# A decoder layer on eight cores: the first part's steps in another order, one down panel in plain fp32, the last half panels' high parts ahead of silu

## The chip, the cores and the metric

The kernel runs on the 8 cores of one Trainium2 chip. Every core computes 64 of the 512 rows of the output; nothing is exchanged between cores. The time is the device time of the slowest core in microseconds. A core has TensorE (matmul and its weight load), VectorE, ScalarE, GpSimd and SyncE, each with its own queue that it works off in order; SyncE here only issues transfers, which run on 16 DMA engines.

## The reference

One layer of a hybrid decoder, in fp32:

```
xn   = rmsnorm(x);  proj = xn @ w_in      # -> b, c, h, q, k, v, indexer (qi, ki, wi), qm, 3 gates
y_a  = (b * causal_dwconv3(c * h)) @ w_a_out
y_b  = (top-128 selection by the indexer, softmax attention of 8 heads with ALiBi) @ w_b_out
y_m  = (4-head cross attention into 256 memory tokens) @ w_m_out
x    = x + (sum_i sigmoid(g_i) * y_i) @ w_o
up   = causal_dwconv3(rmsnorm(x) @ w_up);  gate, val = split(up)
out  = x + (silu(gate) * val) @ w_down
```

x is (1, 512, 1024), the memory 256 tokens, the feed-forward width 2816 (22 tiles of 128). Keys and values are needed for all 512 tokens on each core, everything else for the core's 64 rows and 4 rows ahead of them (the halo of the convolutions), 68 in all.

## The kernel before

**Panels.** All weights come in 76 panels of up to 1 MB, in one fixed order (`plan`, L72): k, qi, q, v, qm, gy, km, vm, c, h, b, the gates, then wa, wy, wm twice, wo four times, and for each of the 11 pairs j of feed-forward tiles two up panels (gate half, value half) and, four pairs behind, a down panel. The down panels 0 to 9 hold two tiles of w_down each (panels 52 to 73 of the list), down 10 and 11 one tile each (half panels, 74 and 75). SyncE loads the panels in order into ten raw buffers; before a load it waits until the buffer's last panel has been used up.

**Two ways to multiply.** For most panels ScalarE copies the raw fp32 panel into a rounded high part (`whi`, L839, the step "split", two pieces) and VectorE subtracts it for the low part (`wlo`, L1040, "split low", two pieces). TensorE then does three fast products (high with high, high with low, low with high; L1181 to L1183). There are four pairs of such buffers, and a split waits until the panel four splits before it was used. Panels for which `whole` (L67) is true are multiplied in plain fp32 out of the raw buffer, without any split: the first halves of up (L1233), and gy 0, gy 1, c 0, c 1 (`own_rows_whole`, L1221 to L1226, two records to a matmul). In the down product the hidden activations stand in `hl` as high part (64 columns, L875, "hidden high") and low part (64 columns, L1167, "hidden low"); one matmul with high and low side by side is made with each part of the weights (L1482, L1483), and the halves are added at the very end (L1173, L1175).

**One list of steps.** `plan` writes out a list of steps. Every engine goes through the same list and issues what is its own of each step, so the list sets the order in each queue: a step that waits holds up what the same engine has behind it. `later(n, step)` puts a step behind the n-th product from then on. With the product of panel p the split of panel p + 3 is issued ahead of it, high and low.

**The first part.** The k panels are multiplied for four token blocks. A chain (square, sum, GpSimd power, "chain norm" at L1053, transpose on TensorE "turn", copy with gain on ScalarE, kT at L753) normalises and turns the keys. The indexer's key goes through L911 (VectorE), L716 (ScalarE) and L913; its queries are turned and copied by L765 (ScalarE) and L943 (VectorE) into q_stack; then "idx" steps (L1410, L850, L1073) sum the scores, "causal" (L1062 to L1065) masks them, and 16 "topk" rounds (L1081, L1082) run on VectorE between other steps. The two transpose banks alternate, so a transpose waits until the one before the last was read.

**The projections of the branches.** wa, wy, wm (L926, L930 on VectorE) fill merged; "turn mg" transposes each half, L781 (ScalarE) and L953 (VectorE) make its high and low part, and wo waits for both.

**The tail.** For the last pair (10) silu comes one product behind the last up product; the splits of the half panels 74 and 75 stand behind it.

## Time and profile before

| | |
|---|---|
| time, median of 3 runs | 324.68 us (323.03 to 327.32) |
| the profiled execution | 322.43 us; span of its slowest core (5) 320.6 us |
| spans of the cores | 317.2 to 320.6 us, mean granted clock 0.979 to 0.991 |
| busy: TensorE | 297.9 us, 93% |
| busy: VectorE | 263.1 us, 82% |
| busy: ScalarE | 193.0 us, 60% |
| busy: GpSimd | 28.6 us, 9% |
| read from HBM | 84.70 MB, mean 265 GB/s |
| chain that ended last | VectorE 40%, TensorE 37%, DMA 10%, ScalarE 6% of the span |

The span goes from the first to the last instruction of a core; the time of the execution has 1.8 us more around it. Busy time is a share over stages with different limits. TensorE's busy time holds matmuls whose ends are modelled and overlap, so that the sum of their durations is more than the time in which they ran.

### The profile page before, as it was taken

The numbers are of one execution on the slowest core, as the hardware profiler recorded it, in microseconds if no ns is written. First come the engines' busy times: TensorE is split into PE (matmuls) and PEld (weight loads), VectorE is DVE, ScalarE is ACT, GpSimd is POOL, SyncE is SP. The second block draws the span as 40 slices with busy tenths as digits, with TensorE's granted clock in tenths as the row PEclk, the third lists the DMA queues.
The fourth block names the chain that finished last, engine by engine and source line by source line (L and its number), as shares of the span: only waits on it lengthen the run. The fifth ranks groups of instructions, "written<-read, shape, count | busy, mean of one in ns | idle before, by whom it ended". The sixth has DMA issues, their size and how long they took to land.

```text
span 320.6 us, 5386 instructions; the slowest of 8 cores (317.2 to 320.6 us)
## 1 busy us (share of the span) xinstructions
PE 297.9 (93%) x2030; PEld 235.0 (73%) x2030; DVE 263.1 (82%) x475; ACT 193.0 (60%) x322; POOL 28.6 (9%) x38
## 2 busy tenths in 40 slices
PE   8699799799999989999999999889999999999944
PEld 8699775699848985455566756546999899999822
DVE  1574886986599999898997779995577999999983
ACT  3667867972385147476589787552645566666621
POOL 2004481060010110000000000000000000000001
PEclk9999799999999999999999999999999999999997
DMA  6999999770249914999698999999989999999401
GB/s 107 326 329 322 342 299 312 296 264 0 60 155 314 311 81 112 312 329 324 245 358 289 307 323 315 336 338 355 328 300 352 323 327 331 345 333 346 160 0 34
DMA packets 13273, 85.30 MB, mean 266 GB/s; under 512 B 1532, under 2 KB 1660, under 8 KB 3904
## 3 DMA queue, kind: packets, MB, share of 16 engines
q1 hardware_dynamic: 12760, 83.83, 79.0%
q0 software_dynamic: 272, 1.05, 1.0%
q8 instruction: 16, 0.26, 0.3%
q10 hardware_dynamic: 216, 0.09, 0.1%
q14 instruction: 9, 0.07, 0.1%
HBM read 84.70 MB, written 0.26 MB: 265 GB/s over the span
## 4 chain that ended last, share of the span: by engine, by line
DVE 40%; PE 37%; DMA 10%; ACT 6%; issue 5%; SPq 1%; POOL 0%; ACTq 0%; DVEq 0%
DVE wlo L1040 21%; PE bank L1181 9%; PE bank L1182 8%; PE bank L1183 8%; DMA x_feat<-x_features 5%; DMA raw<-panel 4%; DVE taps L1145 3%; ACT whi L839 3%; DVE conv L1154 3%; PE bank L1423 3%; PE bank L1226 2%; PE bank L1205 2%; DVE work L1082 2%; PE bank L1444 2%; DVE taps L1140 1%
## 5 line engine op out<-in xcount | busy, mean ns | idle before, releaser
L1040 DVE TENSOR_TENSOR wlo<-raw,whi 128x1024 fp32r<-128x1024 f32 (+2 forms) x119 | 136.6, 1190 | 16.2 <-ACT whi L839 15.7
L839 ACT ACTIVATE whi<-raw 128x1024 fp32r<-128x1024 f32 (+2 forms) x120 | 116.4, 1022 | 8.2 <-DMA raw<-panel 4.7
L1233 PE MATMUL bank<-x_t,raw 128*128 128x66 f32 x352 | 54.2, 251 | 0.9 <-DVE x_t L967 0.6
L1233 PEld LDWEIGHTS bank<-x_t,raw 128*128 128x128 f32 x352 | 51.5, 190 | 1.2 <-DVE x_t L967 0.7
L1181 PE MATMUL bank<-whi,xn_hi 128*128 128x256 f32 x128 | 37.1, 290 | 2.8 <-DVE wlo L1031 1.5
L1182 PE MATMUL bank<-whi,xn_lo 128*128 128x256 f32 x128 | 36.7, 287 | 0.0
L1183 PE MATMUL bank<-wlo,xn_hi 128*128 128x256 f32 x128 | 36.6, 286 | 0.0
L1181 PE MATMUL bank<-whi,xo_hi 128*68 128x512 f32 (+2 forms) x96 | 35.0, 369 | 0.0
L1182 PE MATMUL bank<-whi,xo_lo 128*68 128x512 f32 (+2 forms) x96 | 33.9, 357 | 0.0
L1183 PE MATMUL bank<-wlo,xo_hi 128*68 128x512 f32 (+2 forms) x96 | 33.9, 356 | 0.0
L1181 PEld LDWEIGHTS bank<-whi,xn_hi 128*128 128x128 f32 x128 | 24.8, 194 | 3.5 <-DVE wlo L1031 1.7
L1182 PEld LDWEIGHTS bank<-whi,xn_lo 128*128 128x128 f32 x128 | 24.9, 195 | 0.2
L1247 PE MATMUL bank<-whi,xo_hi 128*66 128x256 f32 x80 | 25.0, 312 | 0.0
L1251 PE MATMUL bank<-whi,xo_lo 128*66 128x256 f32 x80 | 25.0, 312 | 0.0
L1183 PEld LDWEIGHTS bank<-wlo,xn_hi 128*128 128x128 f32 x128 | 24.9, 194 | 0.0
L1252 PE MATMUL bank<-wlo,xo_hi 128*66 128x256 f32 x80 | 22.6, 282 | 0.0
L661 POOL TENSOR_TENSOR c_stats<-c_stats,m_half 128x8 f32<-128x8 f32 (+3 forms) x8 | 16.4, 2051 | 57.3 <-DVE c_stats L905 57.3
L1181 PEld LDWEIGHTS bank<-whi,xo_hi 128*68 128x68 f32 (+1 forms) x96 | 13.2, 138 | 10.3 <-issue 3.2
L824 ACT ACTIVATE silu<-conv 128x128 f32<-128x128 f32 x11 | 3.4, 311 | 28.5 <-DVE conv L1154 28.5
L1181 PE MATMUL bank<-whi,memn_hi 128*128 128x256 f32 x64 | 18.6, 291 | 0.0
L1183 PEld LDWEIGHTS bank<-wlo,xo_hi 128*68 128x68 f32 (+1 forms) x96 | 13.2, 138 | 6.7
L1182 PE MATMUL bank<-whi,memn_lo 128*128 128x256 f32 x64 | 18.0, 281 | 0.0
(212 smaller groups left out, 565.6 us busy)
## 6 DMA issues: line engine op xcount, KB each, us to landing
raw<-panel SPq DMA_DIRECT2D x71, 1024.0 KB, 11.0
raw<-panel SPq DMA_DIRECT2D x4, 512.0 KB, 11.8
x_tok<-x SPq DMA_DIRECT2D x4, 512.0 KB, 18.7
raw<-panel SPq DMA_DIRECT2D x2, 592.0 KB, 22.0
x_feat<-x_features SPq DMA_DIRECT2D x1, 1024.0 KB, 17.6
mem_feat<-mem_features SPq DMA_DIRECT2D x1, 1024.0 KB, 19.3
mem_tok<-mem POOLq DMA_DIRECT2D x1, 1024.0 KB, 13.3
x_feat<-x_features SPq DMA_DIRECT2D x2, 256.0 KB, 5.9
```

The costliest lines, as they stand in the source:

```text
L661: pool.tensor_tensor(st[:, 16:16 + n], st[:, 8:8 + n], m_half[0:rows, 0:n], ALU.pow).then_inc(c_pow, 1)
L839: act.activation(whi[split_at[p] % N_SPLIT][:, sl], raw[place[p]][:, sl], ACT.Copy)\
L1040: dve.tensor_tensor(wlo[at][:, sl], raw[place[p]][:, sl], whi[at][:, sl], ALU.subtract)\
L1145: dve.scalar_tensor_tensor(taps[:, at], up_t[:, i * UPR + 1:i * UPR + 1 + OWN], col(tap_f(1, (i // 2) * FT + 2 * j + i % 2)), taps[:, at], ...
L1154: dve.scalar_tensor_tensor(conv[:, j % 2, at], up_t[:, i * UPR + 2:i * UPR + 2 + OWN], col(tap_f(2, (i // 2) * FT + 2 * j + i % 2)), taps[ ...
L1181: pe.matmul(o, a[0], b[0], start=start, stop=False)
L1182: pe.matmul(o, a[1], b[0], start=False, stop=False)
L1183: return pe.matmul(o, a[0], b[1], start=False, stop=stop)
L1233: return pe.matmul(ps[:, c * UPR:(c + 1) * UPR], w[:, k, c * P:(c + 1) * P], x2_t[:, k, :], start=start, stop=stop)
L1247: pe.matmul(tb[0:UPR, 0:COLS], x2_hi[:, k, :], w[0][:, k, :], start=k == 0, stop=False)
L1251: pe.matmul(tb[0:UPR, 0:COLS], x2_lo[:, k, :], w[0][:, k, :], start=False, stop=False)
L1252: last = pe.matmul(tb[0:UPR, 0:COLS], x2_hi[:, k, :], w[1][:, k, :], start=False, stop=k == KD - 1)
```

## The change

The list of steps is written in another order; the work is the same except for three things: one instruction of "causal" less, down panel 9 in plain fp32, and with it no high and low part of pair 9 of the hidden activations.

- *In the key stage:* the norms, the splits of panels 2 to 4 and the own rows' features (`features 4`) are placed one or two products later or earlier; the position part of "causal" becomes a step of its own ("positions") before the first norm; the own rows' gain, the key factors and the gates' factor become "scales". The own rows' tokens are loaded ahead of panel 3. "causal" stands ahead of the product ki.
- *Panels 7, 8 and 9* are split between the value products, behind indexer steps, no longer during qi and q.
- *Memory keys:* chain norm one product later, not two.
- *wa, wy, wm:* the low parts of the panel three ahead (35 to 40) are issued behind the product and its reader; the second half of merged is turned one product later, not two.
- *Down 9* (panel 73) is whole: TensorE multiplies 64 columns of `hidden` with the raw panel, four matmuls of 512 columns, into the first 64 rows of the banks. It waits for the hidden activations and the panel alone.
- *The last two half panels* are split by ScalarE ahead of silu 10; their low parts come behind silu and behind hidden high.

```diff
@@ -66,7 +66,7 @@
 
 def whole(panel):
 
-    return panel[0] == "up" and panel[1] % 2 == 0 or panel in (("gy", 0), ("gy", 1), ("c", 0), ("c", 1))
+    return panel[0] == "up" and panel[1] % 2 == 0 or panel == ("down", FT // 2 - 2) or panel in (("gy", 0), ("gy", 1), ("c", 0), ("c", 1))
 
 
 def plan():
@@ -97,7 +97,7 @@
             agenda.remove(entry)
 
     def chain(key):
-        later(2, ("chain norm", key))
+        later(1 if key[0] == "km" else 2, ("chain norm", key))
         later(5 if key == ("k", 1, TB // 2 - 1) else 3 if key[0] == "km" else 4, ("turn", key))
 
     indexer = [("idx", h) for h in range(IH)]
@@ -111,15 +111,15 @@
             for b in range(TB) if i == 0 else ():
                 for half in range(2):
                     if (b, half) == (1, 0):
-                        add(("norm", 0), ("norm", 1))
+                        add(("positions",), ("norm", 0), ("norm", 1))
                     if (b, half) == (2, 0):
-                        add(("norm", 2), ("norm", 3), ("split", 2), ("split low", 2))
+                        add(("norm", 2))
                     if (b, half) == (2, 1):
-                        add(("features", 4), ("norm", TB))
+                        add(("norm", 3), ("split", 2), ("split low", 2))
                     if (b, half) == (TB - 1, 0):
-                        add(("split", 3), ("split low", 3))
+                        add(("features", 4), ("norm", TB), ("split", 3), ("split low", 3))
                     if (b, half) == (TB - 1, 1):
-                        add(("split", N_SPLIT), ("split low", N_SPLIT))
+                        add(("scales",), ("split", N_SPLIT), ("split low", N_SPLIT))
                     product("product", ("k", half, b // 2), b % 2)
                     if b % 2 == 1:
                         chain(("k", half, b // 2))
@@ -130,9 +130,13 @@
 
             add(("turn", ("x2", 1)))
         if (kind, i) == ("qi", 0):
-            add(("copy factors",))
-        if p + N_SPLIT - 1 < len(panels) and not whole(panels[p + N_SPLIT - 1]):
-            add(("split", p + N_SPLIT - 1), ("split low", p + N_SPLIT - 1))
+            add(("load memory",))
+        ahead = p + N_SPLIT - 1
+        late = panels[p:ahead] in (panels[4:7], panels[5:8], panels[6:9])
+        late = late or ahead > len(panels) - 3
+        low_behind = kind in ("wa", "wy", "wm")
+        if ahead < len(panels) and not whole(panels[ahead]) and not late:
+            add(("split", ahead), *[("split low", ahead)] * (not low_behind))
         if kind == "up" and i % 2 == 1 and i > 1:
             add(("silu", i // 2 - 1))
         if kind in ("v", "km", "vm"):
@@ -143,6 +147,8 @@
                 for _ in range(2 if (kind, i) == ("v", 0) else 1):
                     add(*(indexer or rounds)[:1])
                     del (indexer or rounds)[:1]
+                if (kind, i) == ("v", 0) and t < 3:
+                    add(("split", p + 1 + t), ("split low", p + 1 + t))
             if kind == "km":
                 chain(("km", i, 0))
         elif kind == "qi":
@@ -150,9 +156,9 @@
             if i == 0:
                 later(1, ("key factors",))
             else:
+                add(("causal",))
                 product("product", ("ki",), 0)
                 later(1, ("turn", ("qi", 0)), ("turn", ("qi", 1)))
-                add(("causal",))
         elif kind in ("q", "qm", "c", "h", "b"):
             product("product", (kind,), i)
             if kind == "q" and i == 1:
@@ -173,7 +179,9 @@
         elif kind in ("wa", "wm", "wy"):
             product("product", (kind, i), 0)
             if kind == "wm":
-                later(1 + i, ("turn", ("mg", i)))
+                later(1, ("turn", ("mg", i)))
+            if not whole(panels[ahead]):
+                add(("split low", ahead))
         elif kind == "wo":
             product("product", ("wo", i % 2), i // 2)
         elif kind == "up":
@@ -187,12 +195,15 @@
                 later(1, ("up back", j))
                 if j < FT // 2 - 1:
                     later(3, ("hidden", j))
+                if j < FT // 2 - 2:
                     later(4, ("hidden high", j), ("hidden low", j))
-                else:
-                    later(1, ("silu", j))
-                    later(2, ("hidden", j), ("hidden high", j), ("hidden low", j))
         else:
             product("down", i)
+            last = FT // 2 - 1, len(panels) - 2
+            if panels[p - 1] == ("up", 2 * last[0] + 1):
+                add(("split", last[1]), ("split", last[1] + 1), ("silu", last[0]), ("split low", last[1]))
+            if panels[p - 2] == ("up", 2 * last[0] + 1):
+                add(("hidden", last[0]), ("hidden high", last[0]), ("split low", last[1] + 1), ("hidden low", last[0]))
         if (kind, i) in at_unit:
             u = at_unit.index((kind, i))
             add(("score", u))
@@ -454,6 +465,10 @@
 
             return hl_a[:, k:k + 2, :] if k < HL_A else hl_b[:, k - HL_A:k - HL_A + 2, :]
 
+        def parts_upto(j):
+
+            return j + 1 - (j > FT // 2 - 2)
+
         tap_f = lambda tap, tile: tap * 2 * FT + tile
         G0 = 3 * 2 * FT
         col = lambda i: cst[:, i:i + 1]
@@ -597,8 +612,8 @@
             load_panel(2)
             load_tokens(3)
             sp.dma_start(row_feat[:, :, :], row_features).then_inc(feat_landed[4], 16)
+            load_tokens(TB)
             load_panel(3)
-            load_tokens(TB)
             for p in range(4, 6):
                 load_panel(p)
             sp.wait_ge(feat_lo, KD * 3)
@@ -639,7 +654,7 @@
                     pool.wait_ge(n_mean, i + 1)
                     pool.tensor_tensor(rstd(i), n_stats[0:rows_in(i), 1, i:i + 1], m_half[0:rows_in(i), 0:1], ALU.pow)\
                         .then_inc(n_rstd, 1)
-                elif step == ("copy factors",):
+                elif step == ("load memory",):
 
                     pool.wait_ge(n_sum, TB)
                     pool.dma_start(mem_tok[:, :, :], mem[0].rearrange("(b p) d -> p b d", p=P))\
@@ -991,11 +1006,10 @@
                         dve.wait_ge(feat_hi, features_before(g) + k + 1)
                         dve.scalar_tensor_tensor(lo[:, k, :], feat[:, k, :], col(g0 + k), hi[:, k, :], ALU.mult,
                                                  ALU.subtract).then_inc(feat_lo, 1)
-                    if g == 4:
-                        dve.tensor_tensor(xo[:, :, :], row_feat[:, :, :],
-                                          cst[:, G0:G0 + KD].unsqueeze(2).to_broadcast([P, KD, R]), ALU.mult)\
-                           .then_inc(xo_done, 1)
-                elif kind == "copy factors":
+                elif kind == "scales":
+                    dve.tensor_tensor(xo[:, :, :], row_feat[:, :, :],
+                                      cst[:, G0:G0 + KD].unsqueeze(2).to_broadcast([P, KD, R]), ALU.mult)\
+                       .then_inc(xo_done, 1)
                     dve.wait_ge(n_rstd, TB)
                     dve.tensor_copy(factors[:, :, :], n_stats[:, 2, 0:TB].unsqueeze(2).to_broadcast([P, TB, ID + IH]))\
                        .then_inc(factors_done, 1)
@@ -1055,14 +1069,15 @@
                        .then_inc(bank_read["dve"], 1)
                 elif kind == "turn":
                     after_turn(step[1])
-                elif kind == "causal":
+                elif kind == "positions":
 
                     dve.wait_ge(pool_const, 8)
                     dve.wait_ge(pos_landed, 16)
                     link(dve.tensor_scalar(far[:, :], far[:, :], pos[:, 0:1], None, ALU.add))
+                elif kind == "causal":
+
                     link(dve.tensor_scalar(score[:, :], far[:, :], 0.0, MASKED, ALU.is_lt, ALU.mult))
-                    link(dve.tensor_scalar(work[:, :], far[:, :], 0.0, FAR, ALU.is_lt, ALU.mult))
-                    link(dve.tensor_tensor(far[:, :], far[:, :], work[:, :], ALU.add))
+                    link(dve.scalar_tensor_tensor(far[:, :], score[:, :], FAR / MASKED, far[:, :], ALU.mult, ALU.add))
                 elif kind == "idx":
                     h = step[1]
                     dve.wait_ge(s_read["act"], h + 1)
@@ -1163,7 +1178,7 @@
                        .then_inc(hid_done, 1)
                 elif kind == "hidden low":
                     j = step[1]
-                    dve.wait_ge(h_hi, j + 1)
+                    dve.wait_ge(h_hi, parts_upto(j))
                     dve.tensor_tensor(hl(2 * j)[:, :, OWN:2 * OWN],
                                       hidden[:, j % 2, :].rearrange("p (c t) -> p c t", c=2),
                                       hl(2 * j)[:, :, 0:OWN], ALU.subtract).then_inc(h_lo, 1)
@@ -1467,11 +1482,21 @@
 
                     d = step[1]
                     p = panel_at["down", d]
-                    w = split_panel(p)
-                    pe.wait_ge(h_lo, DOWN[d][0] // 2 + 1)
+                    pair, n_k = DOWN[d][0] // 2, DOWN[d][1]
+                    if whole(panels[p]):
+
+                        pe.wait_ge(hid_done, pair + 1)
+                        pe.wait_ge(raw_landed[place[p]], 16 * filled[p])
+                        for c in range(n_k):
+                            for half in range(2):
+                                last = pe.matmul(s_bank[half][0:OWN, :], hidden[:, pair % 2, c * OWN:(c + 1) * OWN],
+                                                 whole_panel(p)[:, c, half * 512:half * 512 + 512], start=False, stop=False)
+                        last.then_inc(panel_used, 1)
+                        continue
+                    pe.wait_ge(h_lo, parts_upto(pair))
                     if d == 0:
                         pe.wait_ge(s_read["act"], score_reader.count("act"))
-                    n_k = DOWN[d][1]
+                    w = split_panel(p)
                     for c in range(n_k):
                         k = DOWN[d][0] + c
                         for half in range(2):
```

## Rows read from the trace of the kernel before

**Rows 1.** Spans and mean granted clock of the cores.

```profile
core 0: 317.3 us, clock 0.990
...
core 5: 320.6 us, clock 0.987
```

**Rows 2.** Stretches: length, busy PE, PEld, DVE, ACT, POOL; granted clock, DMA share, GB/s.

```profile
35.80:39.20 3.40, 3.40 (x19) 3.40 (x18) 3.20 (x11) 2.73 (x6) 0.55 (x1) 0.50 1.03 400
...
60.00:112.00 52.00, 52.00 (x371) 44.67 (x372) 44.11 (x76) 27.43 (x49) 8.37 (x8) 1.00 0.58 190
...
181.00:225.00 44.00, 41.06 (x205) 25.98 (x203) 37.24 (x45) 26.73 (x34) 0.00 (x0) 1.00 1.00 329
240.00:302.00 62.00, 61.52 (x539) 58.01 (x538) 59.87 (x139) 39.88 (x61) 0.00 (x0) 1.00 0.96 328
302.00:309.00 7.00, 5.72 (x24) 3.99 (x22) 6.93 (x16) 0.44 (x2) 0.00 (x0) 1.00 0.00 0
...
312.30:315.70 3.40, 3.40 (x8) 2.45 (x8) 1.16 (x2) 1.09 (x3) 1.27 (x1) 0.50 0.01 2
```

**Rows 3.** Timeline of TensorE: start, length, instruction, idle before it and its releaser.

```profile
35.28 0.66 PE L1205 MATMUL bank<-ident,qn 128*128 128x128 f32 x4 [1.86 <-DVE qn L1053]
...
54.93 0.41 PE L1205 MATMUL bank<-ident,qi_tok 68*32 68x68 f32 x4 [0.34 <-ACT kT L753]
...
59.95 0.66 PE L1205 MATMUL bank<-ident,qn 128*128 128x128 f32 x4 [1.83 <-DVE q_stack L943]
...
113.45 0.63 PE L1205 MATMUL bank<-ident,qn 128*128 128x128 f32 x4 [1.09 <-DVE qn L1053]
...
312.27 0.80 PE L1482 MATMUL bank<-whi,hl_b 128*128 128x512 f32 x1 [3.42 <-DVE hl_b L1167]
```

**Rows 4.** Timeline of ScalarE, 48 to 57 us.

```profile
48.20 2.01 ACT L839 ACTIVATE whi<-raw 128x1024 fp32r<-128x1024 f32 x2 [3.04 <-DMA raw<-panel]
...
54.19 0.69 ACT L753 ACTIVATE kT<-bank,cst 128x512 f32<-128x512 f32 x1
```

**Rows 5.** Timeline of VectorE, 49 to 61 us.

```profile
49.30 2.36 DVE L1040 TENSOR_TENSOR wlo<-raw,whi 128x1024 fp32r<-128x1024 f32 x2 [2.00 <-ACT whi L839]
...
52.18 0.67 DVE L911 TENSOR_TENSOR rl<-bank,rl 32x512 f32<-32x512 f32 x1
...
54.92 0.48 DVE L1062 TENSOR_SCALAR far<-far,pos 68x512 f32<-68x512 f32 x1
...
57.07 2.36 DVE L1040 TENSOR_TENSOR wlo<-raw,whi 128x1024 fp32r<-128x1024 f32 x2
59.46 0.78 DVE L943 TENSOR_TENSOR q_stack<-bank,q_stack 32x272 fp32r<-32x272 f32 x2
```

**Rows 6.** Timeline of GpSimd, 105 to 115 us.

```profile
110.06 0.20 POOL L666 TENSOR_TENSOR c_stats<-c_stats,n_stats 128x4 f32<-128x4 f32 x1
```

**Rows 7.** Timelines of ScalarE and VectorE, 190 to 217 us.

```profile
190.49 0.69 ACT L727 ACTIVATE gates<-bank,f_stats 68x512 f32<-68x512 f32 x1 [0.78 <-PE bank L1183]
...
192.16 2.36 DVE L1040 TENSOR_TENSOR wlo<-raw,whi 128x1024 fp32r<-128x1024 f32 x2 [0.91 <-ACT whi L839]
...
215.13 0.43 DVE L953 SCALAR_TENSOR_TENSOR mT_lo<-bank,mT_hi 128x272 fp32r<-128x272 f32 x1
```

**Rows 8.** Matmuls of 512 columns, 90 to 98 and 299.6 to 305.6: busy, mean ns.

```profile
L1226 PE MATMUL bank<-raw,xo 128*68 128x512 f32 x16 | 7.0, 592 | 0.0
...
L1482 PE MATMUL bank<-whi,hl_b 128*128 128x512 f32 x12 | 4.8, 403 | 0.0
```

**Rows 9.** Timeline of VectorE, 303 to 321 us.

```profile
304.11 2.35 DVE L1040 TENSOR_TENSOR wlo<-raw,whi 128x1024 fp32r<-128x1024 f32 x2
...
310.05 1.29 DVE L1040 TENSOR_TENSOR wlo<-raw,whi 128x512 fp32r<-128x512 f32 x2 [0.90 <-ACT whi L839]
...
311.92 0.29 DVE L1167 TENSOR_TENSOR hl_b<-hidden,hl_b 128x128 fp32r<-128x128 f32 x1 [0.38 <-ACT hl_b L875]
...
315.24 0.68 DVE L1173 TENSOR_TENSOR x<-x,bank 64x512 f32<-64x512 f32 x1 [2.10 <-PE bank L1483]
```

## The prediction

> **What bounds the kernel now.** I read the cores first, then the busy time by stage, then the waits of TensorE, and last the two queues (VectorE and ScalarE) around each wait. Cores differ by 3.4 us [rows 1]; the slow one sets the time, so all rows are core 5's. By stage [rows 2] the bound changes. From 60 to 112 us TensorE is busy in all 52.00 of 52.00 us. From 181 to 225 it stands still for 2.9 us, while the DMA share is 1.00. From 240 to 302 VectorE is busy 59.87 of 62.00 us, TensorE 61.52, and the DMA share is 0.96: three resources within 4% of each other. After 302 the transfers are over (share 0.00), and one chain is left: TensorE waits 3.42 us until 312.27 [rows 3], and from 312.3 to 315.7 it does its last eight matmuls at a granted clock of 0.50 (1.2 GHz). Only where TensorE waits, or where VectorE is full, is anything to be won. The change touches five such places: the waits that end at 35.28, 59.95 and 113.45 [rows 3], the stretch from 192 to 216 [rows 7], and the tail [rows 9].
>
> **Part A, up to the first indexer matmul.** The first chain norm moves in front of the low parts of panel 2, so the 1.86 us wait at 35.28 goes; with it probably the half clock from 35.8 to 39.2, worth half of 3.4 us = 1.7 us on TensorE. But this saving meets a gate: panel 6. ScalarE stands 3.04 us for its transfer and splits it at 48.20 [rows 4], and its transfer is no earlier than before (the same bytes go ahead of it, at a DMA share of 1.03 in the stretch of [rows 2]; the own rows' tokens only change places with panel 3, on SyncE's queue, and the issue of panel 6 waits for the low parts of panel 2, which don't move). The low parts of panel 6 end at 51.6 [rows 5], and everything on VectorE queues behind them. Before: chain norm 0.6, key product 52.18, its low part after ScalarE, four causal instructions from 54.9 to 57.05, 2.36 us of panel 7, query stack at 59.46, and TensorE goes on at 59.95. After: panels 7, 8 and 9 are split later, one causal instruction is moved to an idle VectorE before 26 us, and two are made one, of a price like the remaining ones: 0.46 + 0.70 = 1.15 us. Those two now stand ahead of the key product. So key product 53.35, ScalarE's two key stacks and the kT copy behind them start 1.15 us later: kT ends at 54.19 + 0.6 + 1.15 = 55.95. TensorE's transpose of the second query half waits for exactly that copy (0.34 us at 54.93 before [rows 3]), so it starts at 56.0, the second q product at 56.3, ends at 59.3, and the turn that began at 59.95 begins at 59.4: **0.55 us won**. VectorE's query stack is done by 58.1 and no longer the one waited for. TensorE, some 3.5 us earlier up to there (1.86 and 1.7), comes to this wait at about 51.4 instead of 54.6, and stands 4.6 us. Whether its clock falls is the unknown of this part. In the rows, 3.4 us of standing still was followed by 3.4 us at 0.50 [rows 2, 3], and so was the wait of 1.86 us. A fall costs from 0 (it lies inside the wait) to 1.7 us (all of it behind). I take 1.0. Part A is then 0.55 - 1.0 = **-0.45 us** (a loss), with ends +0.55 and -1.15.
> The Trainium skill (TensorE: Matmul & The Clock Gate, section on the HAM clock gate) says that the default state of the array is throttled and that activity releases it, 1.2 GHz when cold and 2.4 GHz when warm. By that rule a new wait of 4.6 us is followed by half clock, the sum would take the full 1.7 us, and the same rule pays the tail back; the trace agrees with 0.50 after both waits.
> The later splits put 2.36 us more on VectorE between 60 and 76 us. From 60 to 112 us it is busy 44.11 of 52.00 us [rows 2], so this is hidden. If that cover is gone, the top-k rounds start up to 2.4 us late.
>
> **Part B, memory keys.** TensorE waits 1.09 us at 113.45 for a chain norm that stands behind top-k rounds [rows 3]. It is now issued one product earlier. Its factors from GpSimd are there at 110.3 [rows 6], so the norm (0.6) is done at 110.9, before TensorE arrives at 112.4. **+1.09 us**; ends 0.6 and 1.1. The load of panel 21 waits for the same products and comes as much earlier.
>
> **Part C, the three output projections.** The low parts of panels 35 to 40 move behind the reader of the product of their step. VectorE was free at 191.25 and began the low parts of panel 35 at 192.16 [rows 7]. Now it first waits for the product wa 0. ScalarE saw the product before that ready at 190.49 [rows 7]; wa 0 is 12 matmuls of 512 columns, and eight took 3.4 us at 0.50, hence 0.21 to 0.23 us each at 1.00 [rows 2, 8], 2.8 us: 193.3. Then VectorE has the same work as before without a pause (7 low parts of 2.27, 6 readers of 0.6 or 1.3 us), so the second merged low part, at 215.13, comes at 216.2, and TensorE, which starts wo right behind it, **loses 1.05 us**. A wait at the first transpose of merged, one part of those 2.9 us, goes, and wins nothing, because VectorE sets the end of this stretch. The second transpose comes one product earlier and waits about 1.2 us; the pause in front of wo becomes 1.8 us. Ends: 0 (ScalarE and TensorE shift so that VectorE doesn't pause) and -2.75 (the clock falls for 3.4 us in that pause). Buffers are freed up to 2.3 us later; the transfers stay queued for over 8 us each here, so the stream goes on.
>
> **Part D, the tail.** Removed for panel 73: two splits of ScalarE, 2.27 us of low parts at 304.11 (2.35 with their overlap), and the low part of hidden 9, 0.20 us [rows 9]. VectorE is full up to 309 (6.93 of 7.00 us [rows 2]), so the last conv ends 2.47 us earlier, at 306.7 instead of 309.15. Before, from there: silu, ScalarE's split, VectorE's low parts at 310.05, hidden, high part, low part 311.92, TensorE 312.27: 3.1 us. Now both half panels are split in front of silu, in ScalarE's pause (0.44 us busy of 7.00 from 302 to 309, the transfers over [rows 2]); the wait is then 1.2 (low parts) + 0.2 + 0.4 (hidden, high) + 0.6 (one half of panel 75, GpSimd has the other) = 2.4 us. TensorE could start at 309.1, 3.2 us earlier. The added work: down 9 in plain fp32, four matmuls of 512 columns. Eight such matmuls, two records each, took 7.0 us, 0.88 us apiece [rows 8], so 3.55 us instead of 8 x 0.23 = 1.85, a cost of 1.7 us on TensorE. It starts when down 8 ends, at about 305.5 (hidden 9 is done where the low parts of panel 73 began, at 304.1), and ends at 309.05: just hidden, and it fills the standing still. So the clock should stay at 1.00, and the first output half is ready after six matmuls of 0.23 instead of 0.43: another 1.2 to 1.35 us. VectorE's first add, 315.24, comes at 310.75: **+4.5 us**. Ends: 2.5 (half of the cover fails, and the clock falls anyway) and 5.
>
> **Sum.** -0.45 + 1.09 - 1.05 + 4.5 = 4.1 us. The middle of the kernel (123 to 302) is shifted as it is: VectorE's work there isn't changed. The profiled execution took 322.43 us (span 320.6 and 1.8 around it) and gives 318.3; the median of the runs shown is 324.68, 2.25 above it, and by the same difference gives **320.6 us**, 1.3% less. A measurement of this kernel can tell about 2% (6.5 us) from no change.
>
> **Rivals.**
> 1. *The early part is worth much more.* Cores differ because something in the first 60 us differs: core 0 is 3.4 us shorter [rows 1]. If the slow cores lose this in the waits at 35.28 and 59.95 [rows 3] and not at panel 6, and if part C is free, then A is 2.4, B 1.1, C 0, D 4.5: 8 us, 316.7 us. For it: both waits are touched. Against it: the 3.04 us for the transfer [rows 4].
> 2. *The tail is only half won.* The plain matmuls start late, or ScalarE, blocked by a half panel that has landed late, holds up silu, or the clock falls at the last matmuls all the same. D is 2.3 us, the sum 1.9: 322.8 us. For it: down 9 ends within 0.1 us of the point where it is hidden, and at half clock it would take 7.1 us. Against it: TensorE has no pause ahead of it any more.
> 3. *The clock takes it, slower than before.* One mechanism: the new pauses of 4.6 us at 51 and 1.2 and 1.8 us around 210 to 217 are each followed by 6.8 us at 0.50, twice the stretch of [rows 2], 3.4 us each. A -2.85, C -4.45, B and D as above: -1.7 us, 326.4 us. It decides from where both stretches last over 5.1 us. Against it: the waits of 1.83 and 1.09 us [rows 3] left no trace in the clock, which is 1.00 from 60 to 112 and from 181 to 225 [rows 2].
> 4. *The change doesn't act*: TensorE is held by the transfers in the last 60 us (share 0.96), and what A and B give is waited away. Then only D is left, less C or not: 320 to 321 us, inside the forecast.
>
> **How the numbers follow.** Forecast (with rival 4) 0.50, rival 1 0.22, rival 2 0.22, rival 3 0.06. The range goes from 315.8 (rival 1 with D at its upper end) to 324.3 (rival 2 with A and C at their lower ends); rival 3 and a part of the tails stay out. Faster by over 2% means below 318.2: rival 1 and a little of the forecast, 0.25. Slower by over 2%, above 331.2, needs rival 3 twice over: 0.03. Within 2%: 0.72.
>
> **What would show it.** A: TensorE without a wait near 35, a wait of about 4.6 us on the kT copy that ends near 56, and the first indexer matmul between 59.5 and 61.5. B: no wait before the memory keys' transposes. C: wo behind the second merged low part about 1 us later, measured from the gates' last product. D: no pause before the last eight matmuls, a clock of 1.00 in them, the last conv 2.5 us earlier against down 6, and four plain matmuls of 0.88 us. The prediction is wrong if the transfers land late by 2 us or more after 190, if the low parts' move in part C wins instead of losing, or if the clock is at 0.50 in the last matmuls.

## The result, and the profile after

The changed kernel takes **319.54 us** (median, 317.67 to 319.96); the kernel before, on the same chip, 323.86 us. The ratio is 0.986, 95% interval 0.9816 to 0.9904: faster by 1.4%. That is a small difference, but its interval lies clear of 1. The time is inside the range and 1.1 us from the forecast (320.6 us). Ratios and means here leave out the slow executions (up to 357 us), in some of which the cores of one or both dies show a lower clock throughout. The execution that was profiled took 319.96 us; its span is 318.1 us.

Every time below is for one core, and cores differ in both kernels. Two cores of the profiled execution (span, mean granted clock):

```profile
core 2: 318.1 us, clock 0.989
...
core 6: 309.8 us, clock 0.991
```

Core 2 sets the time. Its stretches (length; busy PE, PEld, DVE, ACT, POOL; granted clock, DMA share, GB/s), to be laid beside [rows 2]:

```profile
35.80:39.20 3.40, 3.40 (x46) 3.40 (x45) 2.26 (x5) 3.03 (x6) 0.20 (x1) 1.00 1.02 386
54.70:61.50 6.80, 5.37 (x16) 3.19 (x17) 1.54 (x3) 2.75 (x7) 0.00 (x0) 0.51 0.52 189
60.00:112.00 52.00, 52.00 (x362) 43.93 (x361) 44.49 (x73) 30.79 (x52) 6.05 (x8) 0.98 0.54 184
181.00:225.00 44.00, 40.59 (x199) 25.35 (x197) 36.78 (x42) 26.18 (x33) 0.00 (x0) 1.00 0.99 338
240.00:302.00 62.00, 61.51 (x546) 58.33 (x545) 59.87 (x140) 38.23 (x59) 0.00 (x0) 1.00 0.98 330
302.00:309.00 7.00, 7.00 (x28) 4.44 (x27) 6.93 (x16) 2.47 (x5) 2.05 (x1) 1.00 0.01 5
311.00:313.20 2.20, 2.13 (x8) 1.42 (x8) 0.45 (x2) 0.43 (x1) 0.00 (x0) 1.00 0.00 0
```

The half clock at 35.8 is gone (1.00); before, it stood on cores 1 and 5 alone, the two with the longest spans. A new, longer one stands at 54.7 to 61.5 (0.51). The last eight matmuls run at 1.00. The timeline of TensorE on core 2 (start, length, instruction, idle before it and its releaser), beside [rows 3]:

```profile
56.13 0.64 PE L1220 MATMUL bank<-ident,qi_tok 68*32 68x68 f32 x4 [4.44 <-ACT kT L768]
...
113.84 0.60 PE L1220 MATMUL bank<-ident,qn 128*128 128x128 f32 x4
...
212.26 0.44 PE L1220 MATMUL bank<-ident,merged 68*128 68x68 f32 x4 [1.78 <-DVE merged L945]
...
217.11 0.45 PE L1196 MATMUL bank<-whi,mT_hi 128*68 128x512 f32 x1 [1.63 <-DVEq L972]
...
306.98 3.65 PE L1492 MATMUL bank<-raw,hidden 128*64 128x512 f32 x8
311.06 0.50 PE L1507 MATMUL bank<-whi,hl_b 128*128 128x512 f32 x1 [0.44 <-DVE hl_b L1182]
```

The memory keys' transpose at 113.84 has no wait in front of it. Two pauses of 1.78 and 1.63 us stand before wo. The eight records of the plain matmuls fill what was the last standing still, of which 0.44 us is left. The stretch that part C changes runs from ScalarE's last gates function to VectorE's second merged low part, 25.72 us here against 24.63 before:

```profile
190.86 0.69 ACT L742 ACTIVATE gates<-bank,f_stats 68x512 f32<-68x512 f32 x1 [0.78 <-PE bank L1198]
...
216.58 0.42 DVE L968 SCALAR_TENSOR_TENSOR mT_lo<-bank,mT_hi 128x272 fp32r<-128x272 f32 x1
```

**Where the time went.** I cut both timelines at marks that every core has: the first indexer matmul, the first matmul of the first score unit, ScalarE's last gates function, and VectorE's first output add. Core 5 of before against core 2 of after, in us (panel 6's split starts at 48.20 on the one and 48.23 on the other, so the transfers are equal):

| stretch | before | after | difference | forecast |
|---|---|---|---|---|
| start to first indexer matmul (A) | 60.36 | 62.05 | +1.69 | +0.45 |
| to the first score unit (B) | 62.59 | 61.27 | -1.32 | -1.09 |
| to the last gates function | 67.54 | 67.54 | 0 | 0 |
| to the first output add (C and D) | 124.74 | 121.91 | -2.83 | -3.45 |
| to the end | 5.40 | 5.36 | -0.04 | 0 |

The sum is 2.5 us, and 322.43 less 319.96 is 2.47. The medians differ by 4.3 us, because these two executions lie at opposite edges, the shortest shown of before and the longest of after. The mean of all cores' spans is steadier: 319.5 us before (53 executions, those run beside the experiments), 314.6 after (4 executions), 4.9 less. The tail of core 2 is that of seven of the eight cores of after within 0.1 us (121.89 to 121.95; the eighth 123.09, with 0.50 for 3.4 us at 226.2). Part A is not the same for all: the first indexer matmul comes at 53.65 to 62.05 after, at 57.96 to 60.53 before.

### The profile page after: what moved, and what is told of

Read it like the earlier page. It is cut to its first block, busy times and chain, and to the rows that moved or that the text cites. A ratio compares the mean times of both kernels' runs of the same rounds, so it can differ in the third digit from the quotient of the medians.

```text
span 318.1 us, 5378 instructions; the slowest of 8 cores (309.8 to 318.1 us)
## 1 busy us (share of the span) xinstructions
PE 299.3 (94%) x2030; PEld 234.1 (74%) x2030; DVE 260.0 (82%) x471; ACT 191.0 (60%) x319; POOL 26.0 (8%) x38
## 3 DMA queue, kind: packets, MB, share of 16 engines
q0 software_dynamic: 272, 1.05, 1.0%
## 4 chain that ended last, share of the span: by engine, by line
PE 46%; DVE 32%; DMA 10%; ACT 6%; issue 4%; SPq 1%; POOL 0%; ACTq 0%; DVEq 0%
DVE wlo L1054 19%; PE bank L1196 11%; PE bank L1197 11%; PE bank L1198 11%; DMA x_feat<-x_features 5%; DMA raw<-panel 5%; PE bank L1241 4%; DVE taps L1160 3%; DVE conv L1169 3%; PE bank L1438 3%; PE bank L1220 2%; ACT whi L854 2%; DVE taps L1155 2%; PE bank L1459 2%; ACT x_tok L810 1%
## 5 line engine op out<-in xcount | busy, mean ns | idle before, releaser
L1054 DVE TENSOR_TENSOR wlo<-raw,whi 128x1024 fp32r<-128x1024 f32 (+2 forms) x117 | 134.2, 1189 | 16.1 <-ACT whi L854 15.6
L854 ACT ACTIVATE whi<-raw 128x1024 fp32r<-128x1024 f32 (+2 forms) x118 | 114.5, 1022 | 10.9 <-DMA raw<-panel 7.3
L1196 PE MATMUL bank<-whi,xn_hi 128*128 128x256 f32 x128 | 36.3, 284 | 1.6 <-DVE wlo L1054 1.4
L1196 PE MATMUL bank<-whi,xo_hi 128*68 128x512 f32 (+2 forms) x96 | 36.0, 378 | 0.0
L1197 PE MATMUL bank<-whi,xn_lo 128*128 128x256 f32 x128 | 36.0, 281 | 0.0
L1197 PE MATMUL bank<-whi,xo_lo 128*68 128x512 f32 (+2 forms) x96 | 34.9, 367 | 0.0
L1198 PE MATMUL bank<-wlo,xo_hi 128*68 128x512 f32 (+2 forms) x96 | 34.8, 366 | 0.0
L1197 PEld LDWEIGHTS bank<-whi,xn_lo 128*128 128x128 f32 x128 | 24.1, 189 | 0.2
L1198 PEld LDWEIGHTS bank<-wlo,xn_hi 128*128 128x128 f32 x128 | 24.1, 188 | 0.0
L1198 PE MATMUL bank<-wlo,memn_hi 128*128 128x256 f32 x64 | 18.0, 281 | 0.0
```

The lines of the kernel that those rows point to most:

```text
L854: act.activation(whi[split_at[p] % N_SPLIT][:, sl], raw[place[p]][:, sl], ACT.Copy)\
L1054: dve.tensor_tensor(wlo[at][:, sl], raw[place[p]][:, sl], whi[at][:, sl], ALU.subtract)\
L1196: pe.matmul(o, a[0], b[0], start=start, stop=False)
L1197: pe.matmul(o, a[1], b[0], start=False, stop=False)
L1198: return pe.matmul(o, a[0], b[1], start=False, stop=stop)
```

## Experiments on the tail

**The tail alone.** The kernel before with part D only:

```diff
-    return panel[0] == "up" and panel[1] % 2 == 0 or panel in ...
+    return panel[0] == "up" and panel[1] % 2 == 0 or panel == ("down", FT // 2 - 2) or panel in ...
...
+                add(("split", last[1]), ("split", last[1] + 1), ("silu", last[0]), ("split low", last[1]))
...
```

> The kernel before with part D alone (down 9 in plain fp32, both half panels split ahead of silu). Theory, the parts add up: the front is as before, the tail gives its full 4.5 us: time 0.986 of before. The last conv comes 116.2 us after ScalarE has seen the last product of the gates (before 118.67, less 2.47), the last eight matmuls 2.3 us after that conv (before 3.1) and at a clock of 1.00. Rival, the first part carries the change: then this kernel is within 1 us of before. Rival, the tail is held by something else that took 0.6 us of it in the changed kernel (there the conv came 117.95 us after the gates, where 118.67 + 1.09 - 2.47 = 117.3 was due): 116.85 instead of 116.2, time 0.988.

Measured: 320.84 us, ratio 0.9903 (0.9863 to 0.9944). From the gates to the first add it takes 120.80 to 120.87 us on every core, against 123.6 to 125.1 before (mean 124.3): 3.5 us. One part of this differs from core to core. From the start of the last eight matmuls to the first add before took 1.83 to 2.97 us, because the fall of the clock begins up to 1.4 us behind their start; core 5, with 2.97 us, paid most. With the tail changed it is 1.70 or 1.71 on all. The last conv comes only 1.83 us earlier than before, not 2.47. One VectorE and one GpSimd row of core 2 show why:

```profile
304.10 1.05 DVE L1148 TENSOR_TENSOR taps<-up_t,cst 128x256 f32<-128x256 f32 x1
```

```profile
303.40 1.47 POOL L662 TENSOR_TENSOR wlo<-raw,whi 128x512 fp32r<-128x512 f32 x1 [75.01 <-ACT whi L847]
```

The taps instruction took 0.43 us before. With the half panels split early, GpSimd's piece of the last low part becomes ready beside it.

**Everything but the tail.** The kernel after with both edits of part D undone:

```diff
-        late = late or ahead > len(panels) - 3
-            if panels[p - 1] == ("up", 2 * last[0] + 1):
...
```

> The changed kernel without part D: the reordered first part alone, down 9 split as before and the half panels' order as before. Theory: A loses up to 1.5 us on cores where panel 6 lands late and wins up to 4 us where it lands early, B wins 1.1, C loses 1.09: the slowest core, and so the time, within 1 us of before (ratio 0.997 to 1.003); the spread between the cores' spans grows from 3.4 to some 8 us; the second merged low part 25.72 us after the gates' last product (before 24.63). Rival, the first part is worth some 3 us: ratio 0.990.

Measured: 323.11 us, ratio 0.9965 (0.993 to 1.0). So A, B and C together are worth 0.35% (0 to 0.7%), some 1.1 us, and the tail alone 1.0% (0.6 to 1.4%), some 3.1 us: about 1.3 of the 1.4%, and most of it is the tail's. The pause is back, and with it the clock falls on seven of eight cores (core 4: TensorE, and the stretch from there on):

```profile
312.80 0.66 PE L1504 MATMUL bank<-whi,hl_b 128*128 128x512 f32 x1 [3.42 <-DVE hl_b L1179]
```

```profile
312.80:316.20 3.40, 3.40 (x8) 2.35 (x8) 1.26 (x2) 1.23 (x3) 1.28 (x1) 0.53 0.01 2
```

**Plain down panel only.** The kernel after with the half panels' splits behind silu again:

```diff
-        late = late or ahead > len(panels) - 3
+                if j == FT // 2 - 1:
+                    later(1, ("silu", j))
...
```

> The kernel after with the last two half panels split behind silu again, as before; down 9 stays plain. My theory: the half panels' own part was small, because with it GpSimd's low piece runs beside the taps of pair 10 and makes them 1.06 instead of 0.43 us. Here the taps of pair 10 take 0.43 us again and the last conv comes 0.6 us earlier than in the kernel after (gates' last function to last conv about 117.3), then 3.1 us instead of 2.26 to the last eight matmuls: they start about 0.2 us later than in the kernel after, the pause before them is about 0.7 us, the clock stays at 1.00. Time about 319.8, ratio to before 0.986. Rival, the prediction's sum: the splits ahead of silu are worth 0.7 us or more by themselves, and without them the clock may fall in the last matmuls: 320.3 to 321.7, ratio 0.989 to 0.993.

**Early half panels only.** The kernel after with down 9 in high and low parts again:

```diff
-    ... or panel == ("down", FT // 2 - 2) or ...
-                if j < FT // 2 - 2:
+                if j < FT // 2 - 1:
...
```

> The kernel after with down 9 multiplied in high and low parts again, as before; the last half panels are still split ahead of silu. My theory: the clock of the last eight matmuls hangs on the pause before them, and it is the plain matmuls (1.7 us longer on TensorE) and the work taken from VectorE (2.5 us) that shorten it. Here the taps take 1.06 us, the last conv is at the place of before plus 0.6 (gates' last function to last conv about 120.4), then 2.3 to 2.4 us to the last eight; the pause is about 3.2 us, the clock falls to 0.50 in them, the first output add comes only 0.1 to 0.3 us earlier than in the variant without both edits. Time about 323, ratio 0.996. Rival: the pause of 3.2 us and the earlier splits keep the clock up or give 1 us or more: 321.5 or less, ratio 0.991 or less.

Measured: plain alone 320.76 us, ratio 0.985 (0.9768 to 0.9933, too wide to tell it from the kernel after); halves alone 323.42 us, 0.9958 (0.9928 to 0.9988). From the gates to the first add, mean of the cores without a fall of the clock between 210 and 230 us (5, 6, 5 and 7 of the eight):

| kernel | to the last conv | to the last eight | to the first add | sum |
|---|---|---|---|---|
| neither edit | 119.81 | 3.12 | 2.60 (1.76 to 2.97) | 125.5 |
| halves alone | 120.59 | 2.26 | 2.69 (2.36 to 2.97) | 125.5 |
| plain alone | 117.31 | 3.11 | 1.75 | 122.2 |
| both (after) | 117.96 | 2.26 | 1.71 | 121.9 |

The plain down panel is worth 3.3 us in the mean (3.7 on the cores on which the fall of the clock costs most), the early half panels nothing alone and 0.25 on top of it: they shorten the last chain by 0.85 us and lengthen the taps by 0.65 to 0.8. Plain alone, core 0, the last pauses of TensorE, the stretch around them and the taps:

```profile
312.19 0.50 PE L1504 MATMUL bank<-whi,hl_b 128*128 128x512 f32 x1 [0.65 <-DVE hl_b L1179]
314.26 0.50 PE L1504 MATMUL bank<-whi,hl_b 128*128 128x512 f32 x1 [0.36 <-POOL wlo L666]
```

```profile
311.00:315.00 4.00, 2.99 (x10) 1.27 (x8) 2.48 (x6) 1.95 (x4) 1.28 (x1) 1.00 0.00 0
```

```profile
306.96 0.42 DVE L1152 TENSOR_TENSOR taps<-up_t,cst 128x256 f32<-128x256 f32 x1
```

Halves alone, core 5, TensorE, VectorE, GpSimd, and the stretch behind the pause:

```profile
307.30 0.79 PE L1507 MATMUL bank<-whi,hl_b 128*128 128x512 f32 x1 [3.38 <-DVE hl_b L1182]
...
302.11 1.23 DVE L1155 TENSOR_TENSOR taps<-up_t,cst 128x256 f32<-128x256 f32 x1
...
301.76 1.29 POOL L669 TENSOR_TENSOR wlo<-raw,whi 128x512 fp32r<-128x512 f32 x1 [77.81 <-ACT whi L854]
```

```profile
307.30:310.70 3.40, 3.40 (x8) 2.47 (x8) 0.44 (x1) 0.44 (x1) 0.00 (x0) 0.51 0.00 0
```

The first matmul behind the pause of 3.38 us lasts 0.79 us, behind 0.65 us it lasts 0.50. The clock of the last matmuls goes with the pause: behind one of 3.37 to 3.42 us it fell on 21 of 24 cores (all eight before, seven with neither edit, six with the half panels alone), and in the kernels whose pause is under 0.8 us on none. The pause in turn hangs on the plain panel, which takes 2.5 us from VectorE and gives TensorE work for that time.

**The last low piece by VectorE.** The kernel after, but GpSimd does nothing for panel 75; VectorE does that piece behind the hidden low part:

```diff
-            return "pool" if (p, piece) == (len(panels) - 1, 1) else "dve"
+            return "dve"
-                add(..., ("split low", last[1] + 1), ("hidden low", last[0]))
+                add(..., ("split low", last[1] + 1), ("hidden low", last[0]), ("last piece", last[1] + 1))
...
```

> The changed kernel with the last piece of the last half panel subtracted by VectorE, behind hidden low, instead of by GpSimd at 303 to 307 us. Theory: GpSimd's subtraction takes its time from VectorE: the first taps instruction of pair 10 took 1.05 us beside it, where it takes 0.43 otherwise, and that is the 0.63 us missing in part D. So 0.43 again, the last conv 117.3 us after the gates' last product instead of 117.94, TensorE's last eight matmuls without a pause, 0.6 us won in the time. Rival, the long taps instruction comes from something else (TensorE's plain fp32 reads, ScalarE): it stays at 1.05. Rival, VectorE's piece comes too late for the last two matmuls: they wait, and what the conv wins is lost there.

Measured: 320.2 us, ratio 0.9888 (0.9838 to 0.9938): in the time no difference from the kernel after, and on three of its cores the clock was at 0.50 for 6.8 us near 55. In the trace the piece shows plainly (core 0, VectorE):

```profile
304.83 0.43 DVE L1155 TENSOR_TENSOR taps<-up_t,cst 128x256 f32<-128x256 f32 x1
...
309.07 0.69 DVE L1054 TENSOR_TENSOR wlo<-raw,whi 128x512 fp32r<-128x512 f32 x1
```

From the gates to the first add it takes 121.42 us instead of 121.93 (seven of eight cores each): 0.5 us won, too little to see in the time.

## Experiments on the first 60 us

On core 2 of the kernel after, ScalarE and VectorE ahead of the wait that ends at 56.13:

```profile
48.23 2.01 ACT L854 ACTIVATE whi<-raw 128x1024 fp32r<-128x1024 f32 x2 [4.36 <-DMA raw<-panel]
...
55.39 0.69 ACT L768 ACTIVATE kT<-bank,cst 128x512 f32<-128x512 f32 x1
```

```profile
52.20 0.41 DVE L1079 TENSOR_SCALAR score<-far 68x512 f32<-68x512 f32 x1
52.65 0.69 DVE L1080 SCALAR_TENSOR_TENSOR far<-score,far 68x512 f32<-68x512 f32 x1
53.37 0.68 DVE L926 TENSOR_TENSOR rl<-bank,rl 32x512 f32<-32x512 f32 x1
```

On these cores the gate is panel 6, as forecast. So I read the first indexer matmul from the moment at which panel 6 has landed, core by core: 12.2 to 15.4 us before; after, 12.9 to 13.9 on the four cores where it lands at 46.8 or later (waits of 2.54 to 4.45 us, each with 0.50 for 3.4 or 6.8 us that begins in it or up to 1.1 us behind it), 11.4 to 13.2 on the other four, which have no such wait.

**Filler matmuls, 28 and behind the wait.**

```diff
                 elif kind == "qi":
                     pe.wait_ge(qi_done, 1)
+                    if key[1] == 1:
+                        keep_busy(28)
```

> The changed kernel with 28 idle-filling 128x128 matmuls of TensorE (some 3.4 us, results never read) between the transposes of the first and second query half, where it waits 4.4 us. Theory: the clock fell because TensorE stood still there; with the filling the granted clock is 1.00 between 50 and 65 us on every core, and on cores where panel 6 lands at 47 us or later the first indexer matmul comes 12.0 to 12.4 us after that landing instead of 12.9 to 13.9; the slow cores win 1.3 us, the time 0.982 to 0.984 of before. Rival, the clock doesn't matter, because the wait behind it (VectorE's and ScalarE's chain from panel 6) sets the time: no change against 0.986. Rival: the filling itself runs over and delays the transpose: the first indexer matmul is later than 14 us after the landing.

Measured: 326.02 us, ratio 1.0058 (1.0015 to 1.0101). The filler was queued behind the wait for the kT copy, not inside it, and came on top of it (17.7 to 21.5 us from panel 6). It says nothing on the clock.

**The same filler ahead of the wait.**

```diff
+                if key == ("qi", 1):
+                    keep_busy(28)
                 tb = turn_bank(key)
```

> The changed kernel with 28 filling 128x128 matmuls of TensorE (results never read), this time ahead of its wait for the transpose bank of the second query half, so that they run inside the 4.4 us in which it stood still (in the run named fill they stood behind that wait and came on top of it). Theory: the clock falls because TensorE stands still; filled, the granted clock is 1.00 between 50 and 65 us, and where panel 6 lands at 47 us or later the first indexer matmul comes 12.0 to 12.4 us after the landing instead of 12.9 to 13.9 (fast cores don't change). Time 0.982 of before. Rival, the stretch at 0.50 has another cause (a free choice of the chip): it still appears, and nothing is won.

Measured: 322.93 us, ratio 0.9968 (0.9936 to 1.0), slower than the kernel after. The clock did stay at 1.00 behind the transpose on all cores, but the filler was too long. Core 5, TensorE, and ScalarE's copy that the transpose waits for:

```profile
53.40 6.47 PE L1203 MATMUL bank<-ident 128*128 128x128 f32 x56
59.70 0.40 PE L1220 MATMUL bank<-ident,qi_tok 68*32 68x68 f32 x4
```

```profile
55.71 0.69 ACT L768 ACTIVATE kT<-bank,cst 128x512 f32<-128x512 f32 x1
```

The copy ends at 56.4, the filler at 59.7: it overran by 3.3 us.

**Fourteen of them.** The same edit with `keep_busy(14)`.

> The kernel after with 14 filler matmuls (into a bank that is free) ahead of the transpose of the second query half: 28 of them took 6.47 us in the run before, so 14 take 3.2 us, which fits into the wait of 3.8 to 4.45 us of the cores on which panel 6 lands late, and leaves 1.2 us of it. My theory: on those cores the clock fall behind the wait costs 1.5 to 2.4 us, because the second q product runs at 0.50. With the filler that product runs at 1.00: no stretch at 0.50 between 50 and 64 us, and the first indexer matmul comes 11.4 to 11.7 us after panel 6 has landed, where it took 12.9 to 13.9 in the kernel after. Cores on which panel 6 lands early have no wait, and the filler puts 2 to 3.2 us onto them (13.2 to 15). Time 317.5 to 319, ratio 0.980 to 0.984. Rival: the fall costs nothing, since the stretch lies inside the wait; then the late cores stay at 12.9 to 13.9 and the time at 319.5 or above.

Measured: 318.87 us, ratio 0.9854 (0.9813 to 0.9896). Core 0, TensorE, and the stretch behind:

```profile
53.47 3.34 PE L1203 MATMUL bank<-ident 128*128 128x128 f32 x28
57.49 0.41 PE L1220 MATMUL bank<-ident,qi_tok 68*32 68x68 f32 x4 [0.69 <-ACT kT L768]
```

```profile
54.00:61.00 7.00, 6.31 (x47) 5.01 (x46) 2.91 (x5) 3.65 (x8) 0.00 (x0) 1.00 0.89 306
```

On the four cores where the filler fits into the wait (0, 1, 4, 7) the first indexer matmul now comes 11.36 to 11.58 us behind panel 6, against 12.92 to 13.90 on the waiting cores of the kernel after: **the fall of the clock costs 1.5 to 2.5 us** there. A like price shows without any filler in the kernel with part C undone (below), whose first part is that of the kernel after: on cores 1, 5 and 7 the clock stayed at 1.00 behind waits of 1.79, 2.03 and 1.34 us, and the first indexer matmul came at 11.37 or 11.38 us; on the four cores with a fall it came at 12.77 to 13.30. Core 5:

```profile
56.90 0.41 PE L1218 MATMUL bank<-ident,qi_tok 68*32 68x68 f32 x4 [2.03 <-ACT kT L766]
```

With the 14 filler matmuls the other four cores, which had too little or no wait to fill, stand at 12.4 to 14.8 us, and so the time moves little: the intervals of the two kernels overlap.

**Causal behind the key product.**

```diff
-                add(("causal",))
                 product("product", ("ki",), 0)
                 later(1, ("turn", ("qi", 0)), ("turn", ("qi", 1)))
+                add(("causal",))
```

> The kernel after with the two causal instructions behind the reader of the key product, as they stood before. My theory and the prediction agree that they hold up the key stacks and the copy of kT by their 1.15 us: on cores with the wait at 56 it ends 1.1 to 1.2 us sooner (kT copy 6.0 us instead of 7.15 behind the start of panel 6's split), the first indexer matmul comes 10.2 us after panel 6 has landed where the clock stays up and 11.8 to 12.8 where it falls. Time 318.4 to 319, ratio 0.983. Rival: VectorE's two causal instructions then stand ahead of the k_stack and q_stack instructions, which are waited for next, and the first indexer matmul comes as late as in the kernel after (12.9 to 13.9): ratio 0.986.

Measured: 318.57 us, ratio 0.9831 (0.9777 to 0.9885), an interval that overlaps with that of the kernel after; the gain is read from the trace. Core 0, TensorE at the same transpose:

```profile
53.94 0.41 PE L1220 MATMUL bank<-ident,qi_tok 68*32 68x68 f32 x4 [1.49 <-ACT kT L768]
```

Three cores stand at 10.19 us from panel 6 with the clock at 1.00, 1.18 less than the 11.37 with the filler: the price of the two causal instructions, which the forecast put at 1.15. The shorter pauses also fell less often: behind 1.49, 1.75 and 1.99 us the clock stayed up, behind 2.71 and 3.27 us it went to 0.50 for 3.4 us.

**Panel 6 split later.** Its high and low parts behind the first q product and the query transposes:

```diff
-        late = panels[p:ahead] in (panels[4:7], ...
+        late = panels[p:ahead] in (panels[3:6], panels[4:7], ...
+            if (kind, i) == ("q", 0):
+                add(("split", 6), ("split low", 6))
```

> The changed kernel with the split of panel 6 (both parts) moved from ahead of the second query product to behind the first q product and the two query transposes, so that neither ScalarE nor VectorE waits for its transfer ahead of the keys. Theory: the landing of panel 6 is the gate of the first 60 us (idx matmul 11.4 to 13.9 us behind it, on every core): now TensorE has no wait of over 1 us between 20 and 54, its clock stays at 1.00, and the first indexer matmul comes at 54 to 56 us on all cores instead of 53.6 to 62.1; the cores' spans are within 3 us of each other and the time is 4 to 6 us less than the changed kernel's (ratio to before 0.968 to 0.974). Rival, the gate is another (key chain, panels 4 and 5 on VectorE): less than 1.5 us is won. Rival, the transfers can't follow: what is won at 55 us is lost to waits for panels 7 to 9 or in the last 60 us.

Measured: **317.34 us, ratio 0.9804** (0.9751 to 0.9858). The interval still overlaps with that of the kernel after (0.9816 to 0.9904). No core waits over 1 us between 20 and 54 us, and the first indexer matmul comes at 54.4 to 57.8 on every core, instead of 53.7 to 62.1. Core 1, ScalarE: the split that stood at 48 us ahead of the key stacks now runs behind the query stack.

```profile
53.27 0.69 ACT L770 ACTIVATE kT<-bank,cst 128x512 f32<-128x512 f32 x1
54.63 1.61 ACT L782 ACTIVATE q_stack<-bank 32x272 fp32r<-32x272 f32 x4 [0.67 <-PE bank L1222]
56.27 2.01 ACT L856 ACTIVATE whi<-raw 128x1024 fp32r<-128x1024 f32 x2
```

This shows that the spread of the cores at 60 us comes from the order of splits and not from the transfer alone. Panel 6 still lands between 44.8 and 48.7, but where it lands last (cores 3 and 4, 47.59 and 48.74) the first indexer matmul now comes 6.9 and 6.1 us behind it, not 12.9 to 13.9. The three slowest cores (1, 5 and 7, 57.1 to 57.8) are ones on which it lands early; what holds them is open.

## Experiments on part C, and the best version

**The low parts in front again** (part C undone in the kernel after):

```diff
-        low_behind = kind in ("wa", "wy", "wm")
+        low_behind = False
-                later(1, ("turn", ("mg", i)))
+                later(1 + i, ("turn", ("mg", i)))
...
```

> The changed kernel with part C undone: low parts of panels 35 to 40 ahead of the product as before, second half of merged turned two products later. Theory: the second merged low part is back at 24.63 us after the gates' last product (25.72 in the changed kernel), TensorE waits 0.9 and 1.5 us instead of 1.8 and 1.65, and the kernel is 1.1 us faster than the changed one (ratio to before 0.983). Rival, the order behind the product frees or saves something later on: the distance from there to the last conv grows by what is won, and the time is as in the changed kernel (0.986).

Measured: 319.6 us, ratio 0.9828 (0.9682 to 0.9973), too wide an interval to tell it from the kernel after. From the gates to the second merged low part 24.62 us, against 25.72: part C costs 1.1 us, its forecast price. From the gates to the first add 120.83 instead of 121.93 on five cores; but three had the clock at 0.50 from 222.7 to 225.7 on and lost 1.2 to 2.8 us. Core 4, TensorE and the stretch:

```profile
216.04 0.45 PE L1194 MATMUL bank<-whi,mT_hi 128*68 128x512 f32 x1 [1.41 <-DVEq L970]
...
224.67 2.77 PE L1246 MATMUL bank<-x_t,raw 128*128 128x66 f32 x16 [0.59 <-DVE x_t L980]
```

```profile
225.00:234.00 9.00, 8.65 (x50) 8.54 (x50) 3.41 (x7) 3.21 (x6) 0.55 (x1) 0.62 1.01 333
```

The pauses ahead of it, 0.88, 1.41 and 0.59 us, are the same on core 0, whose clock stayed up. These falls near 220 to 228 come in most kernels here, before (core 3) included, on one to four cores; what releases them I did not settle.

**All three together**: panel 6 later, part C undone, the last piece by VectorE.

> The changed kernel with three edits together: panel 6 split later, low parts of panels 35 to 40 as before, the last piece on VectorE. Theory, all three are on the path and add: 5 + 1.1 + 0.6 = 6.7 us less than the changed kernel, ratio to before 0.963 to 0.967. Rival, compute now runs into the transfers in the last 60 us (ScalarE already splits panels 0.1 to 1 us after they land there): a part of it, 2 us or more, is lost, and ScalarE's waits for transfers after 240 us grow by as much.

Measured: **315.66 us, ratio 0.9743** (0.9696 to 0.979), faster than both kernels. It gained less than expected (0.963 to 0.967). Its slowest core:

```profile
core 5: 313.0 us, clock 0.991
```

```profile
221.90:225.30 3.40, 3.40 (x20) 3.40 (x19) 2.40 (x6) 0.33 (x1) 0.55 (x1) 0.51 1.00 333
```

Four of eight cores have that stretch, at 1.1 us each, and between the indexer and the first score unit 0.7 us of part B is gone on most (62.0 instead of 61.3 us).

## Why the prediction was right, and where its steps missed

1. **Part A: the gate was right, the price of the clock was mis-sized.** The wait at 35.28 went with its half clock, which only two cores of before had had. The wait on the kT copy is 4.44 us (forecast 4.6) and ends at 56.13 (56.0). But the step "A fall costs from 0 to 1.7 us, I take 1.0" failed: core 2 had 0.50 for 6.8 us, not 3.4, over the whole second q product, and the experiment with 14 filler matmuls prices it at 1.5 to 2.5 us. The first indexer matmul came at 62.05, outside the 59.5 to 61.5 given, and A was -1.69 us, not -0.45 and below its lower end of -1.15. With the clock up it would have been 48.15 + 11.37 = 59.5, better than the 59.8 of the 0.55 us step. The other miss is that I argued from one core. On cores whose panel 6 lands early there is no wait at all, and A wins (the earliest core moved from 57.96 to 53.65); in the mean of the profiled cores the first indexer matmul moved from 59.3 to 58.4.
   The trace agrees with the rule of the Trainium skill (TensorE: Matmul & The Clock Gate, section on the HAM clock gate) that idleness brings 1.2 GHz back and activity 2.4: 0.50 went with the waits of 2.54 to 4.45 us near 55 in the kernel after; the falls near 220 us came with no such wait ahead of them.
2. **Part B** was 1.32 us (all cores 1.2 to 1.3), forecast 1.09. No wait is left at 113.84.
3. **Part C** was 1.09 us on every core, forecast 1.05; pauses 1.78 and 1.63 us for the 1.2 and 1.8 forecast.
4. **Part D: the mechanism was right, one term was missed.** Forecast 4.5 us, found 3.9 (the 2.83 of the table and the 1.09 of C). The chain behind the last conv is 2.26 us (forecast 2.4), the clock stayed at 1.00 and gave 1.26 us (forecast 1.2 to 1.35), the plain matmuls took 3.65 us (3.55) and ended in front of the last eight, with 0.44 us left. But "the last conv ends 2.47 us earlier" became 1.83 us: 0.63 us is the taps instruction, which runs beside GpSimd's last low piece. The forecast named GpSimd's half of panel 75 as help and did not ask what a split 8 us earlier would set off there. It also gave the early half panels 0.7 us; undoing them alone shows 0.25. And core 5, on which the prediction read the tail, is one of the two on which the fall of the clock at the end cost most: in the mean of the cores the first add comes 3.5 us earlier with the tail alone.
5. **The rivals.** Rival 1 saw rightly that the spread of cores comes from the first 60 us, but the gate is panel 6's place in the queues; moving that narrowed the spread at the first indexer matmul from 8.4 to 3.4 us (before: 2.6). Rival 2 did not come: the cover of the plain matmuls held on all cores. Rival 3's mechanism came in part: 6.8 us at 0.50 in and behind the new wait, on cores 1 and 2, but behind the pauses near 212 and 217 3.4 us at most, on some cores. Rival 4, that the last 60 us wait away what came before, is excluded: from the first score unit to the gates' last function it is 67.5 us in all kernels, and from there to the first add 121.89 to 121.95 us on seven cores of the kernel after whose first indexer matmuls lie 8.4 us apart.

That the median fell by 4.3 us, so near the forecast of 4.1, is in part luck. For the profiled pair the forecasts of A and D were too good by 1.8 us together, and 2.5 us was found. In the mean of the profiled cores, whose spans fell by 4.4 us, A is a gain of 0.9 us where the forecast had a loss of 0.45, and D is short by 1.2. The experiments say the same in the time: A, B and C gave some 1.1 us where their sum was a loss of 0.4, and D some 3.1 where it was 4.5.

The stated range has ends that do not follow from its terms: rival 1 with D at 5 us is 8.5 us and 316.2, not 315.8, and rival 2 with A at -1.15 and C at -2.75 is a loss of 0.5 us and 325.2, not 324.3. The measured time lies inside either.

## What to carry to other kernels

A heavier but simpler form of an operation can pay where an engine would otherwise stand still: four plain matmuls cost TensorE 1.8 us more and shortened the tail by 3.3 in the mean of the cores, through VectorE's queue and through the clock. Where a transfer gates a chain, look at the place of its consumer in the in-order queues before anything else: two steps further back, and no core waited over 1 us for it. A forecast for the slowest core needs the spread of the cores, so read the gate on all of them, and count what a step moved earlier sets free on a third engine.
